# Two delta-rule mixers: chunks of a whole tile in place of half tiles, with side work dealt anew

## The diff under test

The delta rule takes a tile of 128 tokens as one chunk. The inverse has one more level (`GLEVELS`, 64 rows), for both tiles and groups. The loop over two chunks of a tile becomes one pass: the first tile has no state to read, so it makes no w, and the second writes none, so it makes no decayed k. The cumulative sums and the mask are those of a whole tile. q is no longer turned, normalized and turned back: its squares are summed by TensorE with a column of constants, qk reads q where the short convolution left it, and q's norm goes into the epsilon of the norm of the output. For the second tile q is multiplied by the exponent of its decays, which ScalarE takes from PSUM. The tap pairs go by two channel blocks in place of four, and the tables that deal taps, weight units and evacuations are new: 22 tap pairs in glu (13 before), 10 in qkv (12), 84 in mixer (88), 5 behind it (8); qkv prepares 22 weight units on VectorE (24 before), mixer 17 (16), and one more comes behind it.

```diff
-C_ID, C_INC, C_SAME, C_IND0, C_IND1, C_MEAN, C_LVL, C_SYM, N_CONST = 0, 1, 2, 3, 4, 5, 6, 12, 18
+GLEVELS = LEVELS + [64]
+C_ID, C_INC, C_UPTO, C_FAR, C_MEAN, C_LVL, C_SYM, N_CONST = 0, 1, 2, 3, 4, 5, 12, 18
...
     s, c = np.arange(P)[:, None], np.arange(P)[None, :]
     same = (s // CH) == (c // CH)
-    mats = [s == c, same & (s <= c), same, (s < CH) & (c >= 0), (s >= CH) & (c >= 0)]
-    out = [m.astype(np.float32) for m in mats] + [np.full((P, P), 1.0 / D, np.float32)]
-    lower = [((s // (2 * b)) == (c // (2 * b))) & (s % (2 * b) < b) & (c % (2 * b) >= b) for b in LEVELS]
+    mats = [s == c, same & (s <= c), s <= c]
+    out = [m.astype(np.float32) for m in mats] + [np.where(s <= c, 0.0, -FAR).astype(np.float32), np.full((P, P), 1.0 / D, np.float32)]
+    lower = [((s // (2 * b)) == (c // (2 * b))) & (s % (2 * b) < b) & (c % (2 * b) >= b) for b in GLEVELS]
     out += [-(m.T if n else m).astype(np.float32) for n, m in enumerate(lower)]
-    out += [(m | m.T).astype(np.float32) for m in lower]
+    out += [(m | m.T).astype(np.float32) for m in lower[:len(LEVELS)]]
...
-GROUP_STEPS = 12 + 2 * (len(LEVELS) - 1)
+GROUP_STEPS = 10 + 2 * (len(GLEVELS) - 1)
...
-_LEVELS = (len(LEVELS) - 1) * 2 * GROUPS
+_LEVELS = (len(GLEVELS) - 1) * 2 * GROUPS
 SIDE_FIRST = 2
-SIDE_AT = [0, 1, 0, 1, 0, 1, 0, 1, 0, 1, 0, 0] + [0] * _LEVELS + [1, 0, 1, 0, 1, 0, 1, 0, 0, 1, 0, 0]
-SIDE_AT_END = SIDE_AT[:-12] + [1, 0, 1, 0, 0, 1, 0, 0, 0, 0, 0, 0]
+SIDE_AT = [0, 1, 0, 1, 0, 1, 0, 1, 0, 1, 0, 0] + [0] * _LEVELS + [1, 0, 1, 0, 1, 1, 1, 0]
+SIDE_AT_END = SIDE_AT[:-8] + [1, 0, 1, 0, 1, 0, 0, 0]
...
-FIRST_ACT = [0, 1, 0, 1, 0, 1, 0, 0, 1, 1, 0, 0]
-FIRST_DVE = [0, 0, 0, 0, 0, 1, 1, 1, 0, 1, 0, 1]
-ACT_STEPS_AT = later_first(SIDE_AT, FIRST_ACT) * (NT - 1) + later_first(SIDE_AT_END, FIRST_ACT)
-DVE_STEPS_AT = later_first(SIDE_AT, FIRST_DVE) * (NT - 1) + later_first(SIDE_AT_END, FIRST_DVE)
+FIRST_ACT = [0, 1, 1, 1, 0, 0, 0, 0, 1, 1, 0, 0]
+ACT_STEPS_AT = (later_first(SIDE_AT[:-8] + [1, 0, 1, 1, 0, 1, 1, 0], FIRST_ACT) * (NT - 1)
+                + later_first(SIDE_AT_END[:-8] + [1, 0, 1, 1, 0, 0, 0, 0], FIRST_ACT))
+DVE_UNITS_AT = ([0, 1, 0, 0, 0, 1, 1, 2, 0, 1, 0, 1] + [0] * _LEVELS + [1, 0, 1, 0, 0, 0, 0, 0]
+                + [0, 1, 0, 0, 0, 1, 1, 1, 0, 1, 0, 1] + [0] * _LEVELS + [1, 0, 1, 0, 0, 0, 0, 0])
 TAPS_FIRST = [0, 0, 0, 0, 0, 0, 1, 2, 0, 0, 1, 0]
-TAPS_LEVELS = [0, 1, 1, 1] + [1, 1, 1, 1] * (len(LEVELS) - 3) + [0, 1, 0, 0]
-TAPS_AT_ALL = ([2] + TAPS_FIRST[1:] + TAPS_LEVELS + [3, 2, 2, 2, 1, 2, 5, 5, 0, 0, 0, 0]
-               + [1] + TAPS_FIRST[1:] + TAPS_LEVELS + [3, 3, 2, 6, 3, 1, 2, 3, 0, 0, 0, 0])
+TAPS_NEXT = [0, 0, 0, 0, 0, 0, 3, 3, 0, 0, 1, 0]
+TAPS_LEVELS = [0, 1, 1, 1] + [1, 1, 1, 1] * (len(GLEVELS) - 3) + [0, 1, 0, 0]
+TAPS_AT_ALL = (TAPS_FIRST + TAPS_LEVELS + [3, 2, 3, 3, 2, 0, 0, 0]
+               + TAPS_NEXT + TAPS_LEVELS + [3, 3, 3, 3, 2, 2, 0, 0])
...
-                            for n, m in enumerate((C_INC, C_SAME, C_IND0, C_IND1)):
-                                at = (t * 4 + n) * GH
+                            for n, m in enumerate((C_UPTO, C_MEAN)):
+                                at = (t * 2 + n) * GH
                                 last_ = mm(ps[:, 6, at:at + GH], const[:, m, :], gate[:, 2 * t + 1, 0:GH])
...
-                                          const[:, C_INC, :])).then_inc(*up("grow", key))
+                                          const[:, C_UPTO, :])).then_inc(*up("grow", key))
                 heads(b1, lambda o, h: tr(o, qkvT[:, GH + hs + h, tok], ident)).then_inc(*up("turned", ("tm", key, 1)))
+                yield
+                pe.wait_ge(*when("dif_min", key))
+                if t:
+                    pe.wait_ge(*when("dec", ("e", key)))
+                heads(b0, lambda o, h: tr(o, qkvT[:, 2 * GH + hs + h, tok], ident)).then_inc(*up("turned", ("tm", key, 2)))
                 if t:
                     pe.wait_ge(*when("y", ("raw", (tag, t - 1, g))))
-                heads(b2, lambda o, h: tr(o, qkvT[:, hs + h, tok], ident)).then_inc(*up("turned", ("tm", key, 0)))
-                yield
-                pe.wait_ge(*when("dif_min", key))
-                heads(b0, lambda o, h: tr(o, qkvT[:, 2 * GH + hs + h, tok], ident)).then_inc(*up("turned", ("tm", key, 2)))
+                pe.wait_ge(*when("head_square", (key, 0)))
+                for h in range(GROUP):
+                    last_ = mm(ps[:, b2, h:h + 1], W[0][:, h, :], const[:, C_MEAN, 0:1])
+                last_.then_inc(*up("turned", ("qs", key)))
                 yield
                 pe.wait_ge(*when("kn", key))
                 heads(b1, lambda o, h: tr(o, W[1][:, h, :], ident)).then_inc(*up("turned", ("hm", key, 1)))
-                pe.wait_ge(*when("qn", key))
-                heads(b2, lambda o, h: tr(o, W[0][:, h, :], ident)).then_inc(*up("turned", ("hm", key, 0)))
                 yield
                 pe.wait_ge(*when("vb", key))
                 pe.wait_ge(*when("kb", key))
                 heads(b0, lambda o, h: tr(o, W[4][:, h, :], ident)).then_inc(*up("turned", ("hm", key, 2)))
+                yield
                 pe.wait_ge(*when("hm", (key, 1)))
-                pe.wait_ge(*when("qd", key))
-                heads(b1, lambda o, h: tr(o, W[5][:, h, :], ident)).then_inc(*up("turned", ("hm", key, 3)))
-                yield
                 pe.wait_ge(*when("hm", (key, 2)))
                 heads(b0, lambda o, h: mm(o, W[6][:, h, :], W[4][:, h, :])).then_inc(*up("kk", key))
-                pe.wait_ge(*when("hm", (key, 0)))
-                heads(b2, lambda o, h: mm(o, W[6][:, h, :], W[0][:, h, :])).then_inc(*up("qk", key))
+                pe.wait_ge(*when("qn", key))
+                heads(b2, lambda o, h: mm(o, W[6][:, h, :], qkvT[:, hs + h, tok])).then_inc(*up("qk", key))
                 yield
                 pe.wait_ge(*when("tt0", key))
-                pe.wait_ge(*when("hm", (key, 3)))
                 heads(b1, lambda o, h: mm(o, W[1][:, h, :], ident, h == 0)).then_inc(*up("tmt", (key, 0)))
                 yield
...
-                heads(b1, lambda o, h: mm(o, rhs[:, h, GDK:2 * GDK], W[1][:, h, :])).then_inc(*up("wT", key))
+                if t:
+                    heads(b1, lambda o, h: mm(o, rhs[:, h, GDK:2 * GDK], W[1][:, h, :])).then_inc(*up("wT", key))
                 heads(b0, lambda o, h: mm(o, W[1][:, h, :], rhs[:, h, 0:GDK], h == 0)).then_inc(*up("u", key))
                 yield
-                for j in range(2):
-                    ci = 2 * t + j
-                    r = slice(j * CH, (j + 1) * CH)
-                    if j == 0:
-                        pe.wait_ge(*when("wT_out", key))
-                    if ci > 0:
-                        pe.wait_ge(*when("state", (tag, g, ci - 1)))
-                        for h in range(GROUP):
-                            last_ = mm(heads_in(b0)[r, h, :], W[4][:, h, r], state[:, hs + h, :], False)
-                        last_.then_inc(*up("ws", (tag, g, ci)))
-                    yield
-                    pe.wait_ge(*when("v_new", (tag, g, ci)))
-                    if ci < 3:
-                        heads(b1, lambda o, h: mm(o, W[7][r, h, :], W[6][r, h, :])).then_inc(*up("kv", (tag, g, ci)))
-                    for h in range(GROUP):
-                        o = heads_in(b2)[r, h, :]
-                        if ci > 0:
-                            mm(o, W[5][:, h, r], state[:, hs + h, :], True, False)
-                        last_ = mm(o, W[2][r, h, r], W[6][r, h, :], ci == 0, True)
-                    last_.then_inc(*up("o", (tag, g, ci)))
-                    if ci == 3:
-                        turn_z(tag, 0, g)
-                    yield
+                if t:
+                    pe.wait_ge(*when("wT_out", key))
+                    heads(b0, lambda o, h: mm(o, W[4][:, h, :], state[:, hs + h, :], False)).then_inc(*up("ws", key))
+                yield
+                pe.wait_ge(*when("v_new", key))
+                if t == 0:
+                    heads(b1, lambda o, h: mm(o, W[7][:, h, :], W[6][:, h, :])).then_inc(*up("kv", key))
+                for h in range(GROUP):
+                    o = heads_in(b2)[:, h, :]
+                    if t:
+                        mm(o, W[5][:, h, :], state[:, hs + h, :], True, False)
+                    last_ = mm(o, W[2][:, h, :], W[6][:, h, :], t == 0, True)
+                last_.then_inc(*up("o", key))
+                if t:
+                    turn_z(tag, 0, g)
+                yield
...
-                for what, w, b, at in ((1, 6, b1, 4), (0, 3, b2, 0)):
-                    act.wait_ge(*when("turned", ("tm", key, what)))
-                    for h in range(GROUP):
-                        ins = A(W[w][:, h, :], heads_in(b)[:, h, :], ACT.Square, accum_out=sc[:, at + h:at + h + 1])
-                    ins.then_inc(*up("head_square", (key, what)))
+                act.wait_ge(*when("silu_qkv", (tag, 23)))
+                if t:
```

(183 more changed lines are left out.)

6 lines of the change are left out of this document (1 added, 5 removed).

## The computation

```python
def chunk_gated_delta_rule(q, k, v, g, beta):      # CHUNK = 64, 8 heads of 128
    ...
    G = jnp.cumsum(g, axis=-1)                     # within a chunk
    decay = jnp.where(causal, jnp.exp(jnp.where(causal, diff, 0.0)), 0.0)
    a_mat = jnp.where(strict, kk * decay * beta[..., :, None], 0.0)
    lhs = jnp.eye(CHUNK, dtype=jnp.float32) + a_mat
    rhs = jnp.concatenate([v * beta[..., None], k * (beta * jnp.exp(G))[..., None]], axis=-1)
    sol = lax.linalg.triangular_solve(lhs, rhs, left_side=True, lower=True, unit_diagonal=True)
    ...
    def step(state, inp):
        q_c, k_c, u_c, w_c, qk_c, d_c = inp
        v_new = u_c - jnp.einsum("bhck,bhkv->bhcv", w_c, state)
        o_c = jnp.einsum("bhck,bhkv->bhcv", q_c, state) + jnp.einsum("bhcs,bhsv->bhcv", qk_c, v_new)
        state = state * d_c[..., None, None] + jnp.einsum("bhck,bhcv->bhkv", k_c, v_new)
        return state, o_c

def gated_deltanet(qkv, z, beta_logit, a_logit, conv_w, a_log, dt_bias, norm_w, w_o):
    qkv = jax.nn.silu(causal_dwconv(qkv, conv_w))  # 4 taps
    ...
    q = l2norm(q.reshape(b, l, GDN_HEADS, GDN_DK)) * (GDN_DK ** -0.5)
    k = l2norm(k.reshape(b, l, GDN_HEADS, GDN_DK))
    o = chunk_gated_delta_rule(q, k, v, g, beta)
    o = rmsnorm(o, norm_w) * jax.nn.silu(zf)
    return o.reshape(b, l, h * dv) @ w_o

def conformer_conv(glu_in, pw1_b, dw_w, dw_b, ln_g, ln_b, w_o, b_o):
    a, gate = jnp.split(glu_in + pw1_b, 2, axis=-1)
    h = causal_dwconv(a * jax.nn.sigmoid(gate), dw_w) + dw_b       # 31 taps
    return jax.nn.silu(layernorm(h, ln_g, ln_b)) @ w_o + b_o
```

## Baseline

| what | value |
|---|---|
| time, median of 3 runs | 2833.92 us |
| the profiled execution: time, span | 2834.87 us, 2833.1 us |
| TensorE matmul busy, of the span | 2781.6 us, 98% |
| TensorE weight load busy | 2380.8 us, 84% |
| VectorE busy | 1975.8 us, 70% |
| ScalarE busy | 1512.0 us, 53% |
| GpSimd busy | 72.4 us, 3% |
| TensorE granted clock, mean | 0.997 |
| first mixer: glu stage 260 to 290 us, VectorE busy | 22.80 of 30.00 us |
| first mixer: opening steps of the first tile, 360 to 387 us, ScalarE busy | 23.94 of 27.00 us |
| first mixer: chunks of the second tile, 484 to 519 us, TensorE and VectorE busy | 34.80 and 30.65 of 35.00 us |
| one VectorE pass over 128x512, from PSUM, with a level mask | 690 ns |

### Profiler output for the unedited kernel

One profiled execution on the slowest core, in us unless ns is written; L12 is line 12 of the kernel. 1 busy time (PEld: TensorE's weight loads), 2 busy tenths in 40 slices (PEclk: granted clock), 3 DMA queues, 4 the chain that ended last, 5 costly groups with the idle time before them and its releaser, 6 DMA issues.

```text
span 2833.1 us, 38422 instructions
## 1 busy us (share of the span) xinstructions
PE 2781.6 (98%) x15292; PEld 2380.8 (84%) x15292; DVE 1975.8 (70%) x2854; ACT 1512.0 (53%) x2339; POOL 72.4 (3%) x99
## 2 busy tenths in 40 slices
PE   8999999999999999999999999999999999999999
PEld 7879988788888799887888888878888888888887
DVE  5556999975565669998655876675656765677665
ACT  5544755565465547556554644454544554454543
POOL 0000000000000000000000000000000000000000
PEclk9999999999999999999999999999999999999999
DMA  8544520555555445105654446543665656543662
GB/s 297 186 148 161 171 79 31 173 200 188 175 194 189 147 156 179 53 23 202 214 187 170 166 149 196 187 162 118 226 194 171 204 201 193 186 166 112 204 191 84
DMA packets 127810, 470.03 MB, mean 166 GB/s; under 512 B 14494, under 2 KB 14654, under 8 KB 126480
## 3 DMA queue, kind: packets, MB, share of 16 engines
q1 hardware_dynamic: 124560, 453.08, 48.0%
q0 software_dynamic: 3072, 14.51, 1.5%
HBM read 466.48 MB, written 1.05 MB: 165 GB/s over the span
## 4 chain that ended last, share of the span: by engine, by line
PE 83%; DVE 12%; ACT 3%; issue 1%; POOL 0%; DMA 0%; SPq 0%; POOLq 0%; DVEq 0%; ACTq 0%
PE ps L634 80%; DVE w_lo_part L2120 3%; DVE conv_acc L2373 2%; DVE hc L2453 1%; PE ps L861 1%; PE ps L711 1%; DVE wx_lo_part L2120 1%; PE ps L1160 0%; DVE h_part L2153 0%; DVE x_res L2343 0%; POOL stats L2958 0%; DMA w_raw<-in_weights 0%; DVE x_res L2285 0%; DVE lsc L2664 0%; ACT wx_hi_part L1550 0%
## 5 line engine op out<-in xcount | busy, mean ns | idle before, releaser
L2120 DVE TENSOR_TENSOR w_lo_part<-w_raw,w_hi_part 128x1024 fp32r<-128x1024 f32 x459 | 550.3, 1216 | 231.4 <-ACT w_hi_part L1550 229.2
L634 PE MATMUL ps<-w_hi_part,h_part 128*128 128x512 f32 x1976 | 656.6, 397 | 12.1 <-DVE h_part L2153 4.7
L1550 ACT ACTIVATE w_hi_part<-w_raw 128x1024 fp32r<-128x1024 f32 x459 | 478.4, 1056 | 297.6 <-PE ps L634 297.3
L634 PEld LDWEIGHTS ps<-w_hi_part,h_part 128*128 128x128 f32 x1976 | 370.7, 188 | 96.9 <-issue 7.2
L634 PE MATMUL ps<-h_part,w_hi_part 128*128 128x256 f32 (+2 forms) x2008 | 405.7, 317 | 0.0
L634 PE MATMUL ps<-w_lo_part,h_part 128*128 128x512 f32 x988 | 386.2, 391 | 0.0
L2120 DVE TENSOR_TENSOR wx_lo_part<-wx_raw,wx_hi_part 128x1024 fp32r<-128x1024 f32 x222 | 267.7, 1219 | 162.4 <-ACT wx_hi_part L1550 160.7
L634 PE MATMUL ps<-wx_hi_part,h_part 128*128 128x512 f32 x1064 | 353.0, 394 | 2.6 <-issue 2.0
L634 PEld LDWEIGHTS ps<-h_part,w_hi_part 128*128 128x128 f32 (+1 forms) x2008 | 325.8, 189 | 23.5 <-issue 1.5
L1550 ACT ACTIVATE wx_hi_part<-wx_raw 128x1024 fp32r<-128x1024 f32 x222 | 231.7, 1055 | 202.9 <-PE ps L634 202.9
L634 PE MATMUL ps<-h_part,w_lo_part 128*128 128x256 f32 (+1 forms) x1312 | 282.7, 282 | 0.0
(11 more groups left out here) (447 smaller groups left out, 4282.4 us busy)
## 6 DMA issues: line engine op xcount, KB each, us to landing
w_raw<-in_weights SPq DMA_DIRECT2D x569, 512.0 KB, 4.1
wx_raw<-in_weights SPq DMA_DIRECT2D x288, 512.0 KB, 4.2
row<-in_rows POOLq DMA_DIRECT2D x8, 1024.0 KB, 5.2
row<-in_rows POOLq DMA_DIRECT2D x8, 512.0 KB, 3.9
const<-in_const SPq DMA_DIRECT2D x1, 1088.0 KB, 6.3
x_res<-in_x SPq DMA_DIRECT2D x2, 512.0 KB, 5.3
ple_p<-in_p POOLq DMA_DIRECT2D x4, 256.0 KB, 5.1
out<-x_res SPq DMA_DIRECT2D x2, 512.0 KB, 2.6
```

What stands on the lines that cost most here:

```text
L634: return nc.tensor.matmul(out, lhsT, rhs_, start=start, stop=stop, skip_group_check=True)
L1550: A(hi_of(s)[:, 0:wd], raw_of(s)[:, 0:wd], ACT.Copy).then_inc(*up("w_hi", u))
L2120: V.tensor_tensor(lo_of(s)[:, 0:wd], raw_of(s)[:, 0:wd], hi[:, 0:wd], ALU.subtract).then_inc(*up("w_lo", u))
```

## Measured

New time over old: 0.9867, so faster.

The kernel after takes 2796.28 us (median of four runs, 2795.14 to 2797.2) against 2833.82 us before. The ratio is 0.9867, with a 95% interval of 0.985 to 0.9884: 37.5 us less, 18.8 for each of the two mixers. The profiled execution took 2795.81 us, its span is 2794.0 us.

A forecast was written before the change was run, and what follows sets the result against it. The prediction took VectorE to bound each mixer before the delta rule, TensorE the inverse's levels, both the scan. The limits agreed on 9 to 15 us; 11.5 taken, 23 for two mixers: 2833.9 - 23 = 2811 us, range 2797 to 2824.

The forecast's parts named there:

- TensorE and VectorE limit the stretch together: Both mixers: VectorE limits before the delta rule, TensorE in the inverse's levels, both loaded in the scan; 9 to 15 us each.
- 12 us less for VectorE in the limited stretch: Each mixer: about 6 us net from the delta rule, 6 us from tap pairs and a low part moved out.
- since new order costs some waits: Each mixer: the reason given for taking 11.5 us from the agreed 9 to 15 us.
- TensorE's time in the half-tile products: Scan of each mixer: 36.4 us for 208 records; up to 29 us of modelled busy time leave.
- part of it is waiting: Scan of each mixer: of up to 29 us leaving TensorE, only 144 records, 16 us, are sure.
- TensorE's net: Each mixer: TensorE time saved, less 9 us for the added level; 9 to 22 us.
- but those overlap with the rest: Opening steps of each tile: fewer ScalarE squares and copies shorten them, but they overlap other work; no size given.
- The added level: Inverse in each mixer: one more level, 40 records for each of two tiles, 9 us more TensorE time.
- The GLU stage had room: GLU stage: VectorE, busy 22.80 of 30 us, can take six tap pairs of 2 x 0.415 us.
- The prediction's rival: Added levels serial (18 us, both mixers), scan mostly waiting, taps delay GLU: near 2841 us; slower by over 0.2%, chance 0.04.

## Afterwards

### Why the time fell, and why the prediction fell short

**The main cause.** In each mixer the stretch from qkv to the end of the delta rule had two limits at once, TensorE and VectorE, and the change lowered both. In the scan of the first tile before, TensorE filled 32.2 of 32.2 us with 202 records, and VectorE was busy 28.77 us. After, the scan takes 21.3 us, with 137 records on TensorE and 20.29 us of VectorE. Neither half of the change does this alone. VectorE's new dealing (tap pairs and weight units at other places) alone on the half tiles took 2840.7 us, the delta rule by whole tiles with the old dealing took 2819.8 us (before, in the same runs, 2833.1), and both together take 2796.3 us (before, in their runs, 2833.8): +7.5, -13.3 and -37.5 us, 31.7 us more gain than the sum of the two.

Up to about half of these 31.7 us may be the clock and not the load. By whole tiles with the old dealing, TensorE had little to do around the end of a scan while VectorE was busy (1.40 of 4.00 us against 4.00). Just after that its granted clock was 0.50, and it did 20 records in 6 us where the kernel after does 44 (records of several shapes in both). The mean granted clock of those runs was 0.9945. It was 0.9978 with the new dealing alone, 0.9985 before and 0.9995 after. If every lost part of the clock shows in the time, the three changes would be +6, -25 and -35 us at one clock, 16 us more than the sum. This is an estimate from the mean clocks of the runs, and an upper bound for the clock. For the change as a whole the clock is at most 3 of the 37.5 us.

**The direction was right, the size was not.** The prediction was 2811 us, in a range of 2797 to 2824, and the time was 2796.28 us: 37.5 us gained where 23 were forecast. That TensorE and VectorE limit the stretch together was right; what each of them and their waits give back was sized too small.

**The mis-sized steps.** First, the prediction counted 12 us less for VectorE in the limited stretch and took 11.5, "since new order costs some waits". VectorE's busy time there fell by 14.5 us (210.67 to 196.18 in the first mixer), and its idle time fell too, by 3.2 us (17.93 to 14.72). In the scan of the first tile, which TensorE filled before, the idle time fell from 3.4 to 1.0 us. The order cost nothing net. Those two terms are 17.7 us of the 18.8 of a mixer. This is the step that failed: a cost of 0.5 us was set for the order where 3.2 us of waiting went away, and the work that left was 2.5 us more than counted.

Second, it discounted TensorE's time in the half-tile products, 36.4 us in a mixer: of the up to 29 us that leave with them, "part of it is waiting", and only 16 us were called sure. That was wrong for the products that take turns, 17 of the 36.4 us: products of 128x64 and 64x64 alternated, and each change of shape left the weight loads idle for 0.17 us, so two records took 0.36 us where full shapes take 0.22. With the same products merely grouped by shape, the 36.4 us became 28.6, and the kernel took 2825.5 us, 7.6 us less. With all of them at full shape it took 2826.7 us, no less, as the chain then went over to VectorE in the scan. The prediction put TensorE's net at 9 to 22 us a mixer; the 17.7 us by which the stretch fell lie in its upper half.

The Trainium skill, TensorE: Matmul & The Clock Gate, section "Step-by-step: what each phase is for", says that the time of a weight load scales with the columns and that the rows don't matter. The trace of before agrees for the loads of these products: 135 ns for 128x64, 131 for 64x64, 187 for 64x128 and 192 for 128x128. The Trainium skill, TensorEngine Tiling (Array Packing), section "Tiling Modes", says that "Changing tiling mode (not just tile) drains the TensorE". The trace agrees: a gap of 0.17 us stands ahead of the loads at each change between 128x64 and 64x64, and an output of 16 records fell from 2.89 to about 2.04 us when its changes went from seven to one, 0.14 us a change.

Third, the prediction let the opening steps of a tile drop out of the sum ("but those overlap with the rest"). With q's way alone put back in the kernel after, which lengthens those steps, the kernel took 2805.6 us, 9.3 us more than the kernel after (10.9 against its own runs of before). VectorE's extra passes for it, 0.69 us for each of four groups in two mixers, are 5.5 us of work. The mean granted clock of these runs was 0.9983 against 0.9995, which is up to 3.5 us. How much is left for ScalarE's and TensorE's part of the path from the transposes to the first level isn't shown.

Fourth, the prediction had no term for the clock. In the profiled execution before, the granted clock was 0.94 over the opening steps of the first tile, and it is 1.00 there after; by the means of all runs this is worth at most 3 us.

**What held.** The added level is TensorE time, as said: the levels went from 18.3 to 22.6 us a tile, and the scans gave back more, 10.9 us in the first tile and 11.5 in the second (35.1 to 23.6). In qkv VectorE stays near full, 65.50 of 67.80 us after, and the chain lies mostly on it. The GLU stage had room for nine more tap pairs: qkv's first convolution starts at 288.4 us after and at 289.6 before, and between 288.1 and 290.2 us in three kernels that kept the old dealing. The prediction's rival, a slower kernel near 2841 us, did not come about. Its premise that TensorE's time in the scan was mostly waiting is refuted by the grouped products.

**Left open.** The dealing is worth 23.6 us on whole tiles. VectorE's busy time in the limited stretch of the first mixer is 6.5 us less with it (202.68 to 196.18), and up to 14 us of both mixers are the clock's. How the gain splits into the load that is moved out, the new places of what stays, and the clock was not tried. The old dealing had to be respread over a shorter scan, so other places for it could give other numbers.

### What to carry to other kernels

Where two engines are both near full in a stretch, read from the chain which of them fills it. Taking work off the other gained nothing here, and putting 2.8 us of that work into the steps next to it cost 3.7 us; once the first was relieved, the same dealing paid. When two runs are compared, compare their granted clocks too: a pause of TensorE can cost more than its own length, by a lower clock behind it. Small matmuls with full-shape neighbours should be counted by records and by changes of shape, from the start-to-start times in the trace, and grouped by shape if they can't be avoided.

### What the runs showed of the hardware

- Alternating 128x64 and 64x64 products took 0.18 us a record, grouped by shape 0.13, and at full shape 0.11: a product with 64x64 weights was slower than one with 128x128.
- The loads of 64x64 weights were shorter (131 against 192 ns) and this didn't help, as each change of shape left a gap of 0.17 us before the next load.
- In the kernel by whole tiles with the old dealing, TensorE was busy 1.40 of the 4 us from 434 to 438 us; from 440 to 446 us its granted clock was 0.50, the level of 1.2 GHz, and it got through 20 records where the kernel after, at 2.4 GHz, got through 44 in the same steps (records of several shapes in both).
- In the runs of the kernel before, a mean granted clock of 0.999 went with 2832.2 us (twelve runs) and one of 0.998 with 2834.6 us (six runs).
